# Weights in 44 transfers of up to 4 MB instead of 84 of 2 MB, in an encoder layer on eight cores

### What does this kernel compute?

```python
mod = silu(c) @ w_ada + b_ada                 # (1, 6 * 2048): shift, scale and gate, twice
u = LN(x) * (1 + scale1) + shift1
proj = u @ w_in + b_in                        # 6160 columns: gb, gc, hin, q, k, v, o, gates
y_conv = gb * (conv3(gc * hin) + conv_b)
h = mlstm(q, k, v, gates) + flip(mlstm(flipped q, k, v, gates))
y = concat([y_conv, sigmoid(o) * head_norm(h)]) @ w_out
x = LN(ALPHA * x + gate1 * y)
u = LN(x) * (1 + scale2) + shift2
scores = (u @ wq) against 2 x 128 sub-keys    # 8 heads, 16 of 128 * 128 experts picked in each
y = sum over picks of gate * gelu(u . pu[expert]) * pv[expert]
x = LN(ALPHA * x + gate2 * y)
```

### Which lines change?

Where four slots of one group lie side by side and four loads are left, one transfer brings four loads, 4 MB with 32 KB in a row per partition; slots 12 and 13 still get 2 MB at a time. A transfer is issued once all four slots have been used, and one semaphore per four slots tells of its landing.

```diff
+def rows_of(n):
+
+    return 4 if SLOT[n] < 12 and n + 4 <= len(LOADS) else 2
+
+
+TRANSFERS = [0]
+while TRANSFERS[-1] + rows_of(TRANSFERS[-1]) < len(LOADS):
+    TRANSFERS.append(TRANSFERS[-1] + rows_of(TRANSFERS[-1]))
...
-        slot_pairs = [at(f"slot_pair{i}", [P, 2, PART_K, CH], slot_at[2 * i]) for i in range(SLOTS // 2)]
-        slots = [slot_pairs[s // 2][:, s % 2, :, :] for s in range(SLOTS)]
+        slot_quads = [at(f"slot_quad{i}", [P, min(4, SLOTS - 4 * i), PART_K, CH], slot_at[4 * i]) for i in range((SLOTS + 3) // 4)]
+        slots = [slot_quads[s // 4][:, s % 4, :, :] for s in range(SLOTS)]
...
-            for n in range(0, len(LOADS), 2):
-                s = SLOT[n]
-                for slot in (s, s + 1):
+            for n in TRANSFERS:
+                s, rows = SLOT[n], rows_of(n)
+                for slot in range(s, s + rows):
                     last = [m for m in range(n) if SLOT[m] == slot]
                     if last:
                         await_used(sp, last[-1])
...
-                sp.dma_start(slot_pairs[s // 2][:, :, :, :].rearrange("p i k c -> p (i k c)"), weights_d[:, n * D:(n + 2) * D]).then_inc(pair_in[s // 2], 16)
+                sp.dma_start(slot_quads[s // 4][:, 0:rows, :, :].rearrange("p i k c -> p (i k c)"), weights_d[:, n * D:(n + rows) * D]).then_inc(quad_in[s // 4], 16)
...
-                pe.wait_ge(pair_in[SLOT[LOAD[name]] // 2], 16 * (USE[LOAD[name]] + 1))
+                pe.wait_ge(quad_in[SLOT[LOAD[name]] // 4], 16 * (USE[LOAD[name]] + 1))
```

More of the change, by code:

```diff
@@ L107 @@
 USE = [SLOT[:n].count(SLOT[n]) for n in range(len(LOADS))]
+def rows_of(n):
[3 more added lines that the diff above has]
+    TRANSFERS.append(TRANSFERS[-1] + rows_of(TRANSFERS[-1]))
+assert all(SLOT[n] % rows_of(n) == 0 and SLOT[n:n + rows_of(n)] == list(range(SLOT[n], SLOT[n] + rows_of(n))) for n in TRANSFERS)
 LAST_USE = [max(n for n in range(len(LOADS)) if SLOT[n] == s) for s in range(SLOTS)]
@@ L359, in build_layer @@
         c_in = sem("c_in")
-        pair_in = [sem(f"pair_in{i}") for i in range(SLOTS // 2)]
+        quad_in = [sem(f"quad_in{i}") for i in range((SLOTS + 3) // 4)]
         slot_free = [sem(f"slot_free{s}") for s in range(SLOTS)]
```

### What did one profiled run look like?

The page is one execution under the profiler, slowest core; times in us unless marked ns, Lnnn a source line. Parts: engine busy times, 40 slices in busy tenths (PEclk is TensorE's granted clock), DMA queues, the critical chain, the costliest instruction groups (busy, mean ns, idle before and its releaser), DMA issues.

```text
span 917.2 us, 10117 instructions; the slowest of 8 cores (912.3 to 917.2 us)
## 1 busy us (share of the span) xinstructions
PE 647.1 (71%) x3460; PEld 323.4 (35%) x3460; DVE 311.6 (34%) x618; ACT 212.2 (23%) x423; POOL 192.0 (21%) x173
## 2 busy tenths in 40 slices
PE   0566568999889878997947962533633639999993
PEld 0321115656435452222313322432633416433331
DVE  4101001302141101002031478987889895000003
ACT  0720042111001101020002215888508402100000
POOL 5000000000000000000000043877213374345630
PEclk9975559599899988997876895777757859999998
DMA  9999999999999999999999999999999999999993
GB/s 265 363 343 342 347 348 345 348 343 338 341 340 333 344 346 347 344 350 335 348 329 348 348 339 337 336 334 336 341 337 332 333 346 339 336 332 334 328 334 117
DMA packets 33771, 305.63 MB, mean 333 GB/s; under 512 B 6593, under 2 KB 6593, under 8 KB 7643
## 3 DMA queue, kind: packets, MB, share of 16 engines
q1 hardware_dynamic: 12909, 181.16, 57.5%
q0 software_dynamic: 20000, 121.85, 39.4%
q10 hardware_dynamic: 812, 1.97, 0.7%
HBM read 325.21 MB, written 0.52 MB: 355 GB/s over the span
## 4 chain that ended last, share of the span: by engine, by line
DMA 41%; PE 28%; issue 12%; DVE 11%; POOL 5%; ACT 2%; DVEq 1%; SPq 0%; POOLq 0%; ACTq 0%
DMA slot_pair<-weights 25%; DMA gathered<-peer_u,expert 6%; PE ps L1256 6%; DMA gathered<-peer_v,index 5%; PE ps L1179 4%; PE ps L1235 3%; DVE gathered L990 3%; POOL gathered L503 3%; DMA gathered<-peer_v,half_index 2%; DMA x_halo_sb<-x_halo 2%; PE ps L1542 2%; POOL gathered L517 2%; PE ps L1238 2%; PE ps L1530 2%; PE ps L1398 2%
## 5 line engine op out<-in xcount | busy, mean ns | idle before, releaser
L503 POOL DMA_INDIRECT gathered<-peer_u,expert x64 | 102.3, 1598 | 612.5 <-DVEq L981 510.6
L1179 PE MATMUL ps<-slot_pair,cond_pad 128*32 128x512 f32 x704 | 111.0, 764 | 66.0 <-DMA slot_pair<-weights 63.4
L990 DVE SCALAR_TENSOR_TENSOR gathered<-gathered,u_twice 128x2048 f32<-128x2048 f32 x64 | 144.4, 2289 | 16.7 <-DMA gathered<-peer_u,expert 10.0
L1542 PE MATMUL ps<-gathered,w_slot 128*64 128x512 f32 x512 | 112.6, 594 | 9.6 <-DMA gathered<-peer_v,index 7.3
L517 POOL DMA_INDIRECT gathered<-peer_v,index x62 | 69.6, 1123 | 65.1 <-PE ps L1542 45.7
L1542 PEld LDWEIGHTS ps<-gathered,w_slot 128*64 128x64 f32 x512 | 42.7, 137 | 78.5 <-issue 78.5
L1179 PEld LDWEIGHTS ps<-slot_pair,cond_pad 128*32 128x32 f32 x704 | 23.5, 126 | 129.6 <-issue 128.8
L661 ACT ACTIVATE hot<-iota,minus_id 128x128 f32<-128x128 f32 x176 | 53.2, 388 | 9.0 <-issue 4.4
L1132 DVE TENSOR_TENSOR z<-ps,g_row 128x512 f32<-128x512 f32 x2 | 1.4, 692 | 122.7 <-PE ps L1542 122.7
L728 DVE TENSOR_TENSOR mods<-ps,mods 128x512 f32<-128x512 f32 x6 | 4.2, 692 | 113.2 <-PE ps L1179 112.8
L1256 PE MATMUL ps<-slot_pair,y_t 128*64 128x512 f32 x128 | 35.1, 713 | 9.9 <-DVEq L909 6.7
(11 more groups left out here) (296 smaller groups left out, 766.1 us busy)
## 6 DMA issues: line engine op xcount, KB each, us to landing
slot_pair<-weights SPq DMA_DIRECT2D x84, 2048.0 KB, 22.2
gathered<-w_ada_late POOLq DMA_DIRECT2D x8, 1024.0 KB
xn<-x_nat SPq DMA_DIRECT2D x4, 1024.0 KB, 11.7
sk_t<-subkeys ACTq DMA_DIRECT2D x1, 1024.0 KB, 14.3
gathered<-peer_u,expert POOLq DMA_INDIRECT x64
gathered<-peer_v,index POOLq DMA_INDIRECT x62
x_halo_sb<-x_halo SPq DMA_DIRECT2D x1, 528.0 KB
wg<-w_gate ACTq DMA_DIRECT2D x1, 256.0 KB
```

The lines of the kernel that those rows point to most:

```text
L503: pool.indirect_dma_start(gathered[s][:, :], None, pu_d[:, :], bass.IndirectOffsetOnAxis(ap=expert[:, j:j + 1], axis=0)).then_inc(gathered ...
L990: dve.scalar_tensor_tensor(gathered[s][:, :], gathered[s][:, :], 1.0, u2_twice[:, :], ALU.mult, ALU.mult, accum_out=dots[:, j:j + 1]).then ...
L1179: mm = pe.matmul(ps[32 * c:32 * c + 32, ADA_BANK, :], cond_pad[:, k, :], w[:, c, :], start=k == 0, stop=k == KD - 1)
L1542: mm = pe.matmul(outs[c], w_slot[:, chunk, :], gathered[s][:, place:place + CH], start=chunk == CHUNK_ORDER[0], stop=chunk == CHUNK_ORDER[-1])
```

### How long did it take before?

| | us |
|---|---|
| median of 3 runs | 920.19 (919.97 to 920.96) |
| profiled execution | 918.74 |
| its span, slowest core | 917.2 |
| span of the other cores | 912.3 to 916.5 |
| TensorE busy | 647.1 (71%) |
| DMA queue of the weights and x | 57.5% of 16 engines' span, 181.16 MB |
| DMA queue of the gathers | 39.4%, 121.85 MB |

### Did it help?

The edit cost 1.3% of the run time.

| | before | after |
|---|---|---|
| median of 4 runs, us | 920.46 (919.97 to 920.96) | 931.92 (929.33 to 935.86) |
| ratio | | 1.0130, 95% interval 1.0098 to 1.0162 |
| span of the slowest core, us | 917.2 | 929.9 |
| spans of the cores, us | 912.3 to 917.2 | 920.6 to 929.9 |
| packets of the queue of the weights and x | 12,909 | 7,149 |

What follows compares the result with a forecast made beforehand. The kernel was taken as bound by its transfers through its first 545 us. 920.2 - 1.5 (rate) + 4 (gaps) = 922.7 us; the prediction was 922.5 us, with 8 chances in 10 between 915 and 931.

Steps and rivals of the forecast that it cites:

- gaps in the weight stream: Query and key loads, two places of 4 MB: the queue runs empty and transfers start afresh, about 4 us lost.
- Rows of 32 KB bring 1.5 us, perhaps 5: Weight transfers: doubling the row again raises the rate 0.3 to 1%, 1.5 to 5 us of 510 us; low end taken.
- The 2.7% between the gathers and the weights: Gathers with 8 KB rows ran at 337 GB/s, weights with 16 KB at 346; half was supposed to come from row size.
- Where TensorE needs less than the 12.1 us of a transfer, from landing to release, nothing is lost: First eight slots, two places of 4 MB: one lands while the other is consumed, no loss if consumed within 12.1 us.
- 3.7 were under way: Weight queue before: 2 MB took 22.2 us from issue to landing, 6.1 us each to move, so TensorE may lag three transfers.
- Only the query and key loads lose, each second transfer of the key stage some 2 us, 4 us in all: Key stage: each second transfer finds an empty queue, some 2 us; with the query loads about 4 us, never caught up.
- TensorE's 12.5 us for four key loads: Key stage before, 161.69 to 174.16 us: four loads with projections take 12.5 us, just above the 12.1 us of a transfer.
- the sum: Forecast total for the kernel: 920.2 - 1.5 for rate + 4 for gaps = 922.7 us.
- The last output loads end 5 us later, most of which the queued weights cover: After the last landing four output loads remain instead of two, 5.28 us more before the keys; queued weights cover most.

### Why was the prediction right in its direction and wrong in its size?

**Forecast and outcome.** Slower was forecast, 922.5 us with a range up to 931, for gaps in the weight stream of some 4 us. The kernel took 931.92 us: slower by 11.5 us, nearly three times the gaps that were forecast, and outside the range. The whole loss arises in the weight stream: TensorE is done with the last weights 13.7 us later.

**The main cause.** The ring of SBUF slots takes eight loads at first. Handed over four at a time, they hold two transfers. While one moves, the other is being used, and the next can only be issued when TensorE is done with all four loads of it; and it begins on them later, because all four land together. With both of these built in and transfers and rows left at 2 MB and 16 KB, the kernel took 933.4 us, 1.49% over the kernel before (1.32 to 1.66%), as much as the change's 1.30% within the intervals. Late issue alone took 0.31% more (0.03 to 0.60%) and late landing alone 0.63% (0.43 to 0.84%). The loss comes from handing over four loads at a time in so short a ring, and not from the length of a row.

**Rows of 32 KB bring 1.5 us, perhaps 5.** No such gain was seen. Where the DMA engines are busy all the time, both kernels bring 345 to 347 GB/s (90 to 150 us), and with 4 MB only from the load `hin0` on, where the ring has 12 slots and more, the ratio was 1.0004 (0.9974 to 1.0033), too wide to show a gain of half a microsecond. The 2.7% between the gathers and the weights, taken for the size of the row, says nothing on rows of 32 KB. The Trainium skill, "DMA: Bandwidth & Descriptors", section "Measured (HBM→SBUF, 128 partitions, SWDGE, issued from GpSimd)", asks for 1 MiB and more in a transfer for at least 75% of peak, and says that with both cores of an HBM domain streaming each gets about 358 GB/s. The trace agrees with such a ceiling at 345 to 347 GB/s, which 2 MB transfers had reached already.

**Where TensorE needs less than the 12.1 us of a transfer, from landing to release, nothing is lost.** This is the step that failed. Nothing was lost only in the plain rows, where TensorE needs 5 to 6 us for four loads and the rate is 345 GB/s. With the query loads, TensorE needs 9.5 us, and the engines' share falls to 0.72 in the 5 us behind it. The comparison left out two delays that the trace shows. TensorE began on the query loads at 150.5 us, when the next transfer had been moving since 148.1 us; in the plain rows it begins 1.5 to 3.1 us after the next transfer's first packet. And a new transfer moves its first packet 1.0 to 2.3 us after its issue when the queue is nearly empty. Taken off the 12.1 us these two leave some 7 to 9.5 us, an estimate from those numbers. In the key stage TensorE took 11.3 us for four loads, less than 12.1, and the next four still came 14.2 us after the last; their transfer had been issued less than 2 us before the queue was empty. What must hold is that the release comes early enough before the transfer that moves has ended, on each turn; a stage that needs 10 to 13 us per 4 MB has no such reserve. Before, with four places of 2 MB, 3.7 were under way, and the same stage ran at 343 to 346 GB/s.

**Only the query and key loads lose, each second transfer of the key stage some 2 us, 4 us in all.** Mis-sized. With 4 MB in loads 16 to 55 alone, that is from the later plain rows through the query and key loads, the kernel took 933.62 us, 1.15% more (0.60 to 1.70%), 5.5 to 15.6 us against the 4 forecast. The one of its four executions in which no core had a mean clock under 0.829 took 925.88 us, some 6 us more. And TensorE's 12.5 us for four key loads were read as a fixed time, though they were measured at a granted clock of 0.51, about the lower of its two levels (1.2 of 2.4 GHz). After the change four key loads took 6.7 us at 1.00 and the next four 11.3 us at 0.57. With 4 MB in loads 16 to 55 alone, between 200 and 262 us, a core at 0.81 moved 310 GB/s and ended at 932.2 us, a core at 1.00 moved 343 GB/s and ended at 914.2 us; but another core at 0.81 ended at 924.4 us. The clock does not explain the change's 11.5 us by itself: its slowest core had 0.88 between 150 and 262 us, the kernel before 0.86.

**The start was left out of the sum.** TensorE's first matmul waits for 4 MB instead of 2, from 28.8 us to 37.0 us; then come the transposes, and loads 4 to 7 are released at 59 us instead of in two steps from 52 us on. Between 40 and 60 us the engines are busy 0.79 of the time, 1.00 between 40 and 90 us before. With 4 MB in the first four transfers alone the kernel took 922.5 us, 0.24% more (0.13 to 0.35%): 2.2 us.

**The last output loads end 5 us later, most of which the queued weights cover.** It holds as far as the runs show it: with 4 MB from `hin0` on alone, output loads included, the ratio was 1.0004 (0.9974 to 1.0033).

**What stays open.** 4 MB in loads 56 to 103 alone was not run. By the trace there are gaps too (326 GB/s between 262 and 353 us); what the start (2.2 us) and loads 16 to 55 (6 to 10.6 us) leave of the 11.5 us is between nothing and 3 us. Also open is why the start's missing bytes, some 6 us by its window, came to 2.2 us by the medians; the profile is of one of the slower executions. That a lower clock makes a core fall behind is read from which cores did; no run set the clock.

### What carries over to other kernels?

Count a stream's buffers in transfers and not in bytes: doubling the transfer in a ring of fixed size halves the places, and what the consumer may lag shrinks from three transfers to less than one. Ask of each stage how long before the end of the moving transfer the release comes, and not whether the consumer is faster on the average; and see at which granted clock its time was measured; add the later landing and the later release together, as their costs alone (0.3% and 0.6% here) don't add up to that of both (1.5%). Where 2 MB transfers kept the DMA engines busy all the time, as here at 345 to 347 GB/s, transfers of 4 MB brought nothing.

### What did the runs show of the hardware that had not been expected?

**What one core leaves, its neighbour seems to take.** After the change, between 200 and 262 us, cores 0 and 1 moved 349 and 317 GB/s, cores 4 and 5 354 and 305; before, all eight moved 339 to 342. The other pairs are 343 and 313 (cores 2 and 3) and 321 and 328 (cores 6 and 7), so not every pair shows it. With late issue and late landing at 2 MB a transfer, cores 4 and 5 moved 312 and 350, cores 6 and 7 314 and 350. These are core 4 and core 5 after:

```profile
200.00:262.00 62.00, 55.65 (x329) 34.54 (x329) 11.18 (x10) 3.70 (x4) 0.00 (x0) 0.93 1.00 354
```

```profile
200.00:262.00 62.00, 61.10 (x356) 40.32 (x356) 10.48 (x9) 4.30 (x5) 0.00 (x0) 0.88 0.91 305
```

The sum of the two, 659 GB/s, is under the 683 of before, so the neighbour makes good only a part. That the two draw on one memory is inferred from the rates, and so is which cores make a pair; the Trainium skill, "HBM Reference", section "Specifications (TRN2)", says that the two cores of a domain share its bandwidth, and these rates agree. A gap of one core seems to stay with that core: spans spread over 9.3 us after, 4.9 us before, and over 18.0 us where only loads 16 to 55 came in 4 MB.
